# Five projections as unsplit fp32 in four column groups, k-outer, and two adaLN chunks as vector sums

## The chip, the cores and the metric

The kernel runs on the eight cores of one Trainium2 chip. Seven cores hold 74 rows each of a 512-row prompt and 15 rows ahead of them, one core the 32 rows of a sample; every core reads all the weights. The metric is the device time of the slowest core in microseconds. One profiled execution serves for the rows below; it is core 1's, the slowest.

## What is computed

Two layers of an encoder, in fp32:

```
h = rmsnorm(x) * (1 + scale0) + shift0         # shift, scale, gate = silu(c) @ w_ada + b_ada
z = h @ w_in                                   # q, k, v, cq, ckv, kpe, gate
o = concat(differential attention (8 heads), latent attention (8 heads)) * silu(gate)
x = x + gate0 * (o @ w_out_att)                # product "out"
h = rmsnorm(x) * (1 + scale1) + shift1
u, pg = h @ w_in_pool                          # products "u" and "pg"
d = trailing means of u (4 windows) - u
m = d @ w_grp (4 groups of 512) * scale        # product "grp"
x = x + gate1 * ((m * silu(pg)) @ w_out_pool)  # product "pout"
y = rmsnorm(x)
```

A core computes the last five products for M = 89 rows. Their weights are 2048 x 2048 each, those of `grp` four times 512 x 512.

## The kernel before

**Units.** All weights lie in memory as units of 128 x 1024 fp32 (0.5243 MB), 439 of them, in the order in which a planner (`build_schedule`) writes its steps. SyncE loads them in that order (line 691) into 13 slots `w_raw`; it waits until the earlier unit of a slot is used up. Every engine walks through the same list of steps, each with its own queue in that order, so a step that waits holds up whatever its engine has behind it. A unit of the five products holds two k-tiles of 128 rows by 512 columns.

**Split products.** ScalarE rounds a unit to fp32r (`w_hi`, line 1021), VectorE subtracts (`w_lo`, line 1194), and TensorE (helper `mm`, line 762) adds three matmuls for each k-tile, high by high, high by low and low by high, with the 89 rows as the stationary side and 512 weight columns moving, into one PSUM bank for a chunk of 512 columns. The rows are split as well (`og_hi`/`og_lo`, `h1_hi`/`h1_lo`, `d_hi`/`d_lo`, `y_hi`/`y_lo`). Splitting runs ahead by four units (`LEAD`). A chunk goes through all its k-tiles before the next one begins (in `out`, the first four parts of chunks 0 to 2 go ahead, then the rest).

**adaLN.** Twenty-four chunks of 512 columns of `w_ada`, eight units each. Eleven chunks are `ada`: TensorE multiplies unsplit fp32 by `cond32` in four column groups of 32 (four matmuls of 256 columns, each into its own 32 partitions). Thirteen are `vada`: VectorE multiplies a unit's halves by a column of the conditioning vector and adds them up (lines 1207 and 1210), and TensorE sums over partitions later (`modT`). The list `by_vector` holds nine items for a `vada` chunk, eight units and one `expand`.

**Stages.** The first 150 us or so are adaLN and the keys; the wide stage (K, V, latents, with q and gates between) ends at some 480 us, with a share `VADA_EARLY` of `by_vector` in it. The attention follows: 16 heads, each with scores, maximum (`most`), exponentials, normalisation (`norm`), transposes (`turned`) and `values`. In it `fill` is called three times in each of 18 turns and takes an item (of `by_vector`, 51 in all here) from `pending` (the latent queries), `by_vector` and `later` (the sub-norm of the first eight heads, then units of `out`). After the last `uv` unit come 20 units of `out` with the gated sums (`sum`, `square_x`), `norm1` with two `ada` chunks (16 units), and `u`, `pg`, `grp` group by group, with `pool` and `yT` between, then `pout`, `final` and the store. GpSimd loads `x` in the attention, pool state and scales at `norm1`, and the last norm's weights at `pout`.

## Time and profile before

| | us |
|---|---|
| median of 3 runs | 926.01 (925.96 to 927.77) |
| profiled execution, whole | 918.68 |
| its span, slowest core (1) | 917.1 |
| spans of the eight cores | 906.0 to 917.1 |

| engine | busy us | share of span |
|---|---|---|
| TensorE matmul | 767.6 | 84 % |
| VectorE | 593.5 | 65 % |
| ScalarE | 355.6 | 39 % |
| GpSimd | 24.1 | 3 % |

The DMA queues move 247.62 MB, 270 GB/s over the span. A row of a group gives the line and engine, the operation, what it writes and reads, the shape, then the busy time, the mean of one, and the idle time before it with what ended it. Matmuls overlap, so the busy time of one group is that of its union, not the sum of the durations. The granted clock of TensorE is 1.0 or 0.5 of 2.4 GHz; a stretch shows the mean.

### The profile page before, as it was taken

Reading aid. Unit: us, or ns where it says so; the run is one execution under the profiler, and the core shown is the slowest. Engines: PE = TensorE matmul, PEld = TensorE weight load, DVE = VectorE, ACT = ScalarE, POOL = GpSimd, SP = SyncE. Lnnn points to the kernel's source line nnn. Section 1 sums busy time; section 2 is a strip of 40 time slices with the busy share of each in tenths; the row PEclk is TensorE's granted clock in tenths of the full one; section 3 lists DMA queues with packets and bytes.
Section 4 is the critical chain, followed back from the end, with each engine's and each line's share of the span. In section 5 each row is a group of like instructions: output and inputs, shape, how many; then the busy total and the mean of one; then the engine's idle time right before and its main releaser. Section 6 shows DMA issues by size and latency. Waiting matters only on the chain.

```text
span 917.1 us, 12902 instructions; the slowest of 8 cores (906.0 to 917.1 us)
## 1 busy us (share of the span) xinstructions
PE 767.6 (84%) x4026; PEld 554.2 (60%) x4026; DVE 593.5 (65%) x873; ACT 355.6 (39%) x497; POOL 24.1 (3%) x49
## 2 busy tenths in 40 slices
PE   0568889799899869999986598977999869999995
PEld 0126557577677647766854387666787546777663
DVE  3252342556787686696856755767788457888886
ACT  3121211333334424334212223223336447777773
POOL 2000000200000000000001000000000000000000
PEclk9968998899999979989998667988999879999998
DMA  8999999999999757977967455544679999999992
GB/s 223 320 337 325 328 311 307 297 290 265 315 335 296 267 180 230 329 238 260 302 227 239 140 194 200 178 130 143 219 252 336 323 341 333 330 336 331 334 347 110
DMA packets 68051, 247.62 MB, mean 270 GB/s; under 512 B 8504, under 2 KB 8580, under 8 KB 67032
## 3 DMA queue, kind: packets, MB, share of 16 engines
q1 hardware_dynamic: 64752, 235.12, 77.7%
q0 software_dynamic: 3232, 11.68, 4.7%
q8 instruction: 34, 0.56, 0.2%
q14 instruction: 33, 0.27, 0.1%
HBM read 244.93 MB, written 1.84 MB: 269 GB/s over the span
## 4 chain that ended last, share of the span: by engine, by line
PE 59%; DVE 14%; DMA 11%; issue 7%; ACT 5%; SPq 2%; DVEq 1%; ACTq 0%
PE banks L762 58%; DMA w_raw<-in_weights 11%; DVE vada L1210 5%; DVE w_lo L1194 3%; ACT w_hi L1021 2%; SPq L691 1%; PE banks L774 1%; ACT pd L1106 1%; DVE xT L1263 1%; DVE pd L1377 1%; DVE st L1344 0%; ACT h_hi L1081 0%; DVE st L1341 0%; ACT banks L1056 0%; DVE ckv_p L1287 0%
## 5 line engine op out<-in xcount | busy, mean ns | idle before, releaser
L1194 DVE TENSOR_TENSOR w_lo<-w_raw,w_hi 128x1024 fp32r<-128x1024 f32 x233 | 278.4, 1222 | 100.4 <-ACT w_hi L1021 96.7
L1021 ACT ACTIVATE w_hi<-w_raw 128x1024 fp32r<-128x1024 f32 x233 | 240.7, 1055 | 172.5 <-PE banks L762 85.9
L1210 DVE SCALAR_TENSOR_TENSOR vada<-w_raw,cond,vada 128x512 f32<-128x512 f32 x195 | 146.2, 749 | 15.1 <-issue 0.8
L762 PE MATMUL banks<-h_hi,w_hi 128*128 128x512 f32 (+1 forms) x336 | 137.3, 409 | 14.2 <-DVE w_lo L1194 14.2
L762 PE MATMUL banks<-h_hi,w_lo 128*128 128x512 f32 (+1 forms) x336 | 134.3, 400 | 0.0
L762 PE MATMUL banks<-h_lo,w_hi 128*128 128x512 f32 (+1 forms) x336 | 134.3, 400 | 0.0
L762 PE MATMUL banks<-w_hi,h_hi 128*89 128x512 f32 x240 | 99.5, 414 | 14.6 <-DVE w_lo L1194 10.5
L762 PE MATMUL banks<-w_raw,cond 128*32 128x256 f32 x704 | 60.0, 469 | 54.4 <-DMA w_raw<-in_weights 39.9
L762 PE MATMUL banks<-w_hi,h_lo 128*89 128x512 f32 x240 | 97.0, 404 | 0.0
L762 PE MATMUL banks<-w_lo,h_hi 128*89 128x512 f32 x240 | 96.9, 404 | 0.0
L762 PEld LDWEIGHTS banks<-h_hi,w_hi 128*128 128x128 f32 (+1 forms) x336 | 64.7, 193 | 38.0 <-issue 23.3
L762 PEld LDWEIGHTS banks<-h_hi,w_lo 128*128 128x128 f32 (+1 forms) x336 | 64.2, 191 | 15.3
L762 PEld LDWEIGHTS banks<-h_lo,w_hi 128*128 128x128 f32 (+1 forms) x336 | 64.8, 193 | 14.2
L762 PEld LDWEIGHTS banks<-w_raw,cond 128*32 128x32 f32 x704 | 21.5, 124 | 85.3 <-issue 79.2
L762 PEld LDWEIGHTS banks<-w_hi,h_hi 128*89 128x89 f32 x240 | 38.5, 160 | 35.2 <-issue 20.9
L762 PEld LDWEIGHTS banks<-w_hi,h_lo 128*89 128x89 f32 x240 | 38.4, 160 | 19.3 <-issue 1.6
L762 PEld LDWEIGHTS banks<-w_lo,h_hi 128*89 128x89 f32 x240 | 38.5, 161 | 15.7 <-issue 1.3
L1223 DVE TENSOR_TENSOR mod<-banks,c_biasT 128x4 f32<-128x4 f32 x24 | 3.9, 161 | 64.7 <-PE banks L762 64.4
L762 PE MATMUL banks<-pt,ckv_p 128*128 128x178 f32 x160 | 30.0, 351 | 10.6 <-ACT pt L1120 10.6
L762 PE MATMUL banks<-ckvT,qlp 128*89 128x272 f32 x128 | 33.9, 410 | 4.2 <-ACT oT L1123 2.2
L762 PEld LDWEIGHTS banks<-pt,ckv_p 128*128 128x128 f32 x160 | 28.9, 218 | 11.3 <-issue 11.1
L762 PEld LDWEIGHTS banks<-ckvT,qlp 128*89 128x89 f32 x128 | 20.5, 163 | 13.9 <-issue 5.7
(230 smaller groups left out, 838.8 us busy)
## 6 DMA issues: line engine op xcount, KB each, us to landing
w_raw<-in_weights SPq DMA_DIRECT2D x439, 512.0 KB, 8.4
xT<-in_xT SPq DMA_DIRECT2D x4, 1024.0 KB, 14.5
v_p<-in_given_v POOLq DMA_DIRECT2D x5, 512.0 KB, 27.2
kT<-in_given_k POOLq DMA_DIRECT2D x4, 544.0 KB, 14.4
given_c<-in_given_c POOLq DMA_DIRECT2D x1, 1024.0 KB, 20.5
x<-in_x_rows POOLq DMA_DIRECT2D x1, 712.0 KB, 6.6
scale_b<-in_scale_pool POOLq DMA_DIRECT2D x1, 712.0 KB, 11.5
gfin_b<-in_gfin POOLq DMA_DIRECT2D x1, 712.0 KB, 10.2
```

The costliest lines, as they stand in the source:

```text
L691: sp.dma_start(raw[:, s.slot], i["weights"][s.unit]).then_inc(raw_in[s.slot], 16)
L762: return pe.matmul(out, lhsT, rhs, start=start, stop=stop)
L774: m = pe.transpose(dst[0:width, q * n_rows:(q + 1) * n_rows], src[:, q * width:(q + 1) * width], c["ident"][0:n_rows, 0:n_rows])
L1021: act.activation(hi[:, w.high], raw[:, w.slot], ACT.Copy).then_inc(w_upper, 1)
L1106: ins = act.activation(halves(pd[0:M, f.buffer, e, 0:NK]), PS[0:M, 2 * e:2 * e + 2, 0:HALF], ACT.Exp, bias=t[:, 2 + e:3 + e], scale=DIFF_S ...
L1194: dve.tensor_tensor(lo[:, w.slot], raw[:, w.slot], hi[:, w.high].bitcast(F32), ALU.subtract).then_inc(w_lower, 1)
L1210: dve.scalar_tensor_tensor(out=acc, in0=w, scalar=cond[:, k:k + 1], in1=acc, op0=ALU.mult, op1=ALU.add).then_inc(vada_sum, 1)
L1223: dve.tensor_tensor(mod[:, which, ks], PS[:, s.bank, 0:4], c["biasT"][:, which, ks], ALU.add).then_inc(free, 1)
L1263: dve.scalar_tensor_tensor(out=xT[:, k], in0=row_mask[:], scalar=mod[:, 0, k:k + 1], in1=xT[:, k], op0=ALU.mult, op1=ALU.add).then_inc(x_s ...
L1377: mine.after(dve.reciprocal(rso, rso))
```

## The change

The five products are no longer split: TensorE multiplies the loaded fp32 units directly with unsplit rows (`oT`, `h1`, `d`, `y`). Their 89 rows are cut into blocks of 32, 32 and 25. A `round` is four matmuls of 512 columns in four column groups: the three blocks of one of the chunks 0 to 2 for one k-tile, into partitions 0 to 95 of that chunk's bank, and one block of the fourth chunk, into partitions 96 to 127 of one of the same three banks. Forty-eight rounds make a product of 2048 columns (12 for `grp`). The order is k-outer: all four chunks go on together, over three banks. A unit is now one k-tile by 1024 columns, two chunks; the number of units is the same. In `out` and `pout` the last three k-tiles run chunk by chunk (`STAGGER`), in `grp` all of them.

The first 39 rounds of `out` enter `later`: one at each `fill` and two more in each of the last two turns, the rest behind the attention's list. Twenty-four of the 48 need only the first eight heads; the others enter as the `uv` units come. The two `ada` chunks at `norm1` become `vada`. `VADA_EARLY` goes from 0.55 to 0.45 of a list of 135 items instead of 117; the last chunk (`LATE_VADA`) is taken one unit every third round of `out` and `u`, the others in the wide stage and the attention. The sum of the fourth chunk is three operations, since its blocks lie in three banks. `u`, `pg` and `grp` each finish for all columns before the next one begins; their results leave PSUM at `u_out`, `pg_out` and `y_row`. During the last part of the attention and the tail one row bank (5) serves `modT` and `uv`. The store of the pool rows and the load of the last norm's weights are issued after `u` and `pg`.

```diff
+BLOCKS = -(-M // TW)
+COLUMN_KINDS = ("out", "u", "pg", "grp", "pout")
+COLUMN_BANKS = {"out": (2, 3, 6), "u": (0, 1, 5), "pg": (2, 3, 6), "grp": (0, 1, 5), "pout": (2, 3, 6)}
+STAGGER = {"out": 3, "u": 0, "pg": 0, "grp": 4, "pout": 3}
+LATE_VADA = 1
-SPLIT_KINDS = ("K", "V", "C", "P", "q", "cq", "gate", "out", "u", "pg", "grp", "pout")
+SPLIT_KINDS = ("K", "V", "C", "P", "q", "cq", "gate")
-         "uv": 1, "out": 8, "u": 8, "pg": 8, "grp": 2, "pout": 8}
+         "uv": 1, "out": 32, "u": 32, "pg": 32, "grp": 8, "pout": 32}
-VADA_EARLY = 0.55
+VADA_EARLY = 0.45
...
+    def round_(kind, k, c, fourth_k, fourth_b):
+
+        for key in ((kind, k, c // 2), (kind, fourth_k, 1)):
+            if key not in found.column_unit:
+                part = len([u for u in found.column_unit if u[0] == kind])
+                s = unit(kind, key[2], part)
+                s.k = key[1]
+                found.column_unit[key] = s
...
+        n_k = PARTS[kind] // 2
+        if c == 1:
+            found.column_unit[kind, k, 0].done = n.done
+        if c == 2:
+            found.column_unit[kind, k, 1].done = n.done
...
+    def rounds(kind):
+
+        n_k = PARTS[kind] // 2
+        even = n_k - STAGGER[kind]
+        own = [(k, c) for k in range(even) for c in range(3)] + [(k, c) for c in range(3) for k in range(even, n_k)]
+        fourth = [(k, b) for k in range(n_k) for b in range(BLOCKS)]
+        return [lambda o=o, f=f: round_(kind, *o, *f) for o, f in zip(own, fourth)]
...
-    for n_a, a in enumerate(late[FIRST:-2]):
+    for n_a, a in enumerate(late[FIRST:]):
...
+            at = 3 * (HEADS + s.x - 2)
+            for go in output[at:min(at + 6, 3 * (KT - STAGGER["out"]))]:
+                later.insert(0, go)
...
-            for p in range(4):
-                for j in range(2):
-                    later.append(lambda j=j, p=p: unit("out", j, p))
+            later.append(one_row_bank)
+            later.extend(output[:3 * HEADS])
             later.reverse()
...
-    ada_even = [len(by_vector) / fills, 0.5]
+    ada_even = [(len(by_vector) - 9 * LATE_VADA) / fills, 0.5]
...
-            take(output, 2)
-    take(pending, len(pending))
-    take(by_vector, len(by_vector))
-
-    def gate_rows_of(a, p, at):
-
-        if p == at:
-            found.turn["gateb", a] = lane("gateb", 7, chunk=a)
-
-    def sums_of(kind, j, p, at=0):
-
-        if j and p == at:
-            add("sum", what=kind, chunk=j - 1)
-        elif j and p == at + 2:
-            add("square_x", what=kind, chunk=j - 1)
-
-    def last_sums_of(kind):
-        add("sum", what=kind, chunk=3)
-        add("square_x", what=kind, chunk=3)
+            take(later, 2)
...
+    take(by_vector, len(by_vector) - 9 * LATE_VADA)
...
+    def column(items, between, at=0):
+
+        for n_r, go in enumerate(items[at:]):
+            go()
+            if n_r % 3 == 2 and by_vector:
+                take(by_vector, 1)
+                if not by_vector:
+                    expand(late[-1])
+            for also in between.get(at + n_r, ()):
+                also()
...
+    even = 3 * (KT - STAGGER["out"])
+    between = {even + j + (j == 3): [lambda j=j: gate_rows(GATE0[j])] for j in range(4)}
+    between[3 * KT - 6] = [lambda: sums("out", 0)]
+    between[3 * KT - 3] = [lambda: sums("out", 1)]
+    column(output, between, even)
+    sums("out", 2)
+    sums("out", 3)
...
-    for go in chunk_units("ada", late[-2]):
-    expand(late[-2])
+    column(rounds("u"), {2: [lambda: lane("h1T", 7, j=2)], 5: [lambda: lane("h1T", 4, j=3)]})
+    add("u_out")
+    column(rounds("pg"), {3 * g + 3: [lambda g=g: lane("pool", 4, g=g)] for g in range(4)})
+    add("pg_out")
+    column(rounds("grp"), {3: [lambda: add("y_row", g=0)], 6: [lambda: lane("yT", 7, g=0)], 7: [lambda: add("y_row", g=1)],
...
+    column(rounds("pout"), between)
+    sums("pout", 2)
+    sums("pout", 3)
...
+                    tasks = [(3, s.fourth[0], s.fourth[1], BLOCKS, s.fourth[1])]
+                    tasks += [(s.own[1], s.own[0], b, b, s.own[1]) for b in range(BLOCKS)]
+                    for chunk, k, b, tile, bank in tasks:
+                        t = PLAN.column_unit[s.what, k, chunk // 2]
+                        rows = slice(TW * b, min(TW * b + TW, M))
+                        at = 4 * chunk + k if s.what == "grp" else k
+                        dst = PS[TW * tile:TW * tile + rows.stop - rows.start, COLUMN_BANKS[s.what][bank], :]
+                        m = mm(dst, by_rows[s.what][:, at, rows], raw[:, t.slot, chunk % 2 * COL:(chunk % 2 + 1) * COL], k == 0, k == n_k - 1)
+                    m.then_inc(unit_done, 1)
...
+                    for q in range(4):
+                        k = 4 * s.j + q
+                        ins = dve.tensor_scalar(h1[:, k], PS[:, s.lane, q * M:(q + 1) * M], aff[:, 1, k:k + 1], mod[:, 2, k:k + 1],
+                                                ALU.mult, ALU.add)
+                    ins.then_inc(lane_free[s.lane], 1)
...
-                    dve.tensor_tensor(stage[0:M, s.chunk % 2], PS[0:M, t.bank, :], gate_b[:, layer, cs], ALU.mult).then_inc(x_gated, 1)
-                    dve.wait_ge(x_gated, 4 * layer + s.chunk + 1)
+                    for rows, src in pieces(s.what, s.chunk):
+                        dve.tensor_tensor(stage[rows, s.chunk % 2], src, gate_b[rows, layer, cs], ALU.mult).then_inc(x_gated, 1)
...
+            src = w[s.k * P:(s.k + 1) * P, j * UNIT:(j + 1) * UNIT]
```

## Rows read from the trace of the kernel before

**Rows 1.** the page, part 2: the span in 40 slices of 22.9 us

```profile
DMA  8999999999999757977967455544679999999992
GB/s 223 320 337 325 328 311 307 297 290 265 315 335 296 267 180 230 329 238 260 302 227 239 140 194 200 178 130 143 219 252 336 323 341 333 330 336 331 334 347 110
```

**Rows 2.** stretches: length; busy us by engine; TensorE clock; DMA share; GB/s

```profile
275.00:480.00 205.00, 184.65 (x820) 138.65 (x818) 145.41 (x222) 72.59 (x107) 0.00 (x0) 0.96 0.78 260
480.00:580.00 100.00, 75.63 (x416) 59.12 (x417) 63.45 (x127) 25.35 (x65) 3.99 (x7) 0.73 0.58 189
580.00:640.00 60.00, 47.43 (x249) 38.92 (x249) 44.34 (x90) 18.53 (x33) 0.53 (x1) 0.89 0.48 150
640.00:686.00 46.00, 45.67 (x259) 37.16 (x258) 34.39 (x61) 15.49 (x22) 0.00 (x0) 0.99 0.67 225
686.00:901.00 215.00, 198.16 (x1007) 134.40 (x1007) 166.67 (x172) 147.03 (x172) 3.09 (x6) 0.96 0.99 333
901.00:917.10 16.10, 5.52 (x24) 3.42 (x22) 7.58 (x12) 3.40 (x6) 0.00 (x0) 0.79 0.14 41
```

**Rows 3.** groups by line, 686 to 901 us: busy us, mean ns | idle before

```profile
L1194 DVE TENSOR_TENSOR w_lo<-w_raw,w_hi 128x1024 fp32r<-128x1024 f32 x121 | 144.0, 1222 | 33.3 <-ACT w_hi L1021 30.6 <-DVE pg L1447 0.5 <-issue 0.4
L1021 ACT ACTIVATE w_hi<-w_raw 128x1024 fp32r<-128x1024 f32 x120 | 124.6, 1056 | 30.1 <-DMA w_raw<-in_weights 15.8 <-PE banks L762 13.8
```

**Rows 4.** the chain that ended last, shares by line: 480:580, 580:640, 640:686

```profile
by line: PE banks L762 58.8%; issue 8.1%; DVE vada L1210 7.5%; ACT pd L1106 5.3%; DVE st L1341 3.9%; PE banks L774 3.1%; DVE v_p L1285 1.4%; ACT L1106 1.3%; DVE pd L1353 1.1%; ACT pt L1120 1.0%; PE banks L904 0.8%; DVE st L1344 0.7%; ACT ql
...
by line: PE banks L762 32.8%; DVE vada L1210 19.0%; issue 17.1%; DVE pd L1377 8.0%; DVE st L1344 6.1%; ACT pm L1110 2.1%; DVE w_lo L1194 2.0%; DVE oT L1378 2.0%; ACT og_hi L1136 1.5%; ACT pt L1120 1.5%; DVE st L1345 1.0%; DVE pd L1370 0.9%;
...
by line: PE banks L762 97.4%; PE banks L774 2.5%; issue 0.7%
```

**Rows 5.** loads of weights issued by SyncE, 480 to 685.9 us and after

```profile
L691 SPq DMA_DIRECT2D w_raw<-in_weights x72: 327/328/383, 479.8 to 685.8; - x72
...
L691 SPq DMA_DIRECT2D w_raw<-in_weights x129: 327/328/3454, 685.8 to 887.0; - x129
```

**Rows 6.** timeline, TensorE: start us, us, line, tile, shape; split matmuls of out

```profile
699.19 0.39 PE L762 MATMUL banks<-w_lo,og_hi 128*89 128x512 f32 x1
699.42 0.40 PE L762 MATMUL banks<-w_hi,og_lo 128*89 128x512 f32 x1
```

**Rows 7.** groups by line, TensorE, 494.4 to 496.1 us: unsplit fp32 at full clock

```profile
L762 PE MATMUL banks<-w_raw,cqT 128*89 128x512 f32 x5 | 2.3, 598 | 0.0
```

**Rows 8.** timeline, TensorE: adaLN in four column groups at full clock

```profile
719.46 3.66 PE L762 MATMUL banks<-w_raw,cond 128*32 128x256 f32 x64
```

**Rows 9.** groups by line, TensorE, 727 to 733 us: the same at half clock

```profile
L762 PE MATMUL banks<-w_raw,cond 128*32 128x256 f32 x40 | 4.4, 627 | 0.0
```

**Rows 10.** groups by line, VectorE, 480 to 686 us

```profile
L1210 DVE SCALAR_TENSOR_TENSOR vada<-w_raw,cond,vada 128x512 f32<-128x512 f32 x85 | 63.7, 749 | 6.0 <-issue 0.4 <-DVE mod L1223 0.2
L1194 DVE TENSOR_TENSOR w_lo<-w_raw,w_hi 128x1024 fp32r<-128x1024 f32 x15 | 18.3, 1223 | 3.7 <-ACT w_hi L1021 3.5
...
L1207 DVE TENSOR_SCALAR vada<-w_raw,cond 128x512 f32<-128x512 f32 x5 | 2.4, 487 | 0.1
```

**Rows 11.** timeline, VectorE: sums of two units

```profile
597.45 1.60 DVE L1210 SCALAR_TENSOR_TENSOR vada<-w_raw,cond,vada 128x512 f32<-128x512 f32 x2
...
599.32 1.61 DVE L1210 SCALAR_TENSOR_TENSOR vada<-w_raw,cond,vada 128x512 f32<-128x512 f32 x2
```

**Rows 12.** timeline, VectorE: the norm between the layers, first and last step

```profile
720.13 0.69 DVE L1404 TENSOR_TENSOR stage<-banks,gate_b 89x512 f32<-89x512 f32 x1 [3.60 <-PE banks L762]
...
726.33 0.53 DVE L1429 TENSOR_TENSOR h_t<-banks,aff 128x356 f32<-128x356 f32 x1 [1.56 <-PE banks L774]
```

**Rows 13.** timeline, all engines: the end

```profile
906.12 0.40 PE L762 MATMUL banks<-w_hi,y_lo 128*89 128x512 f32 x1
906.76 0.69 DVE L1404 TENSOR_TENSOR stage<-banks,gate_b 89x512 f32<-89x512 f32 x1 [2.75 <-PE banks L762]
...
912.67 2.31 SPq L694 DMA_DIRECT2D out_y<-x  x4
```

More of the change, by code:

```diff
@@ L354, in fill @@
         take(later, 1)
-    output = [lambda p=p: unit("out", 2, p) for p in range(4)]
-    output.reverse()
+    output = rounds("out")
     add("pads")
@@ L395, in build_schedule, with gate_rows @@
+    take(by_vector, len(by_vector) - 9 * LATE_VADA)
     take(later, len(later))
-    take(output, len(output))
+    if not by_vector:
+        expand(late[-1])
+    n.attention = False
     unit("uv", HEADS // 2 - 1)
-    for j in range(4):
-        if j == 1:
-            expand(late[-3])
-        first = 0 if j == 3 else 4
-        for p in range(first, 8):
-            unit("out", j, p)
-            gate_rows_of(GATE0[j], p, first)
-            sums_of("out", j, p, first)
-    last_sums_of("out")
+    def gate_rows(a):
+        found.turn["gateb", a] = lane("gateb", 7, chunk=a)
@@ new lines, in column, with sums @@
+    def column(items, between, at=0):
[3 more added lines that the diff above has]
+                take(by_vector, 1)
+                if not by_vector:
+                    expand(late[-1])
+            for also in between.get(at + n_r, ()):
+                also()
+    def sums(kind, c):
+        add("sum", what=kind, chunk=c)
+        add("square_x", what=kind, chunk=c)
+    even = 3 * (KT - STAGGER["out"])
+    between = {even + j + (j == 3): [lambda j=j: gate_rows(GATE0[j])] for j in range(4)}
@@ L446, in build_schedule @@
+    add("y_row", g=2)
+    add("y_row", g=3)
+    between = {6 * j + 8: [lambda j=j: gate_rows(GATE1[j])] for j in range(4)}
+    between[2] = [lambda: lane("yT", 7, g=2)]
+    between[5] = [lambda: lane("yT", 4, g=3)]
+    between[3 * KT - 6] = [lambda: sums("pout", 0)]
+    between[3 * KT - 3] = [lambda: sums("pout", 1)]
+    column(rounds("pout"), between)
+    sums("pout", 2)
+    sums("pout", 3)
     add("final")
@@ L647, in program @@
         for s in UNITS:
-            if (s.kind in ROW_KINDS or s.kind in ("out", "pout")) and s.last:
+            if s.kind in ROW_KINDS and s.last:
                 row_last[s.kind, s.chunk] = s
@@ L656, in rows_out, with pieces, gated @@
             return row_free[s.bank], s.row_turn + 1
+        def pieces(kind, chunk):
+            banks = COLUMN_BANKS[kind]
+            if chunk < 3:
+                return [(slice(0, M), PS[0:M, banks[chunk], :])]
+            blocks = [(TW * b, min(M - TW * b, TW)) for b in range(BLOCKS)]
+            return [(slice(at, at + n), PS[TW * BLOCKS:TW * BLOCKS + n, banks[b], :]) for b, (at, n) in enumerate(blocks)]
+        def gated(layer, chunk):
+            return (3 + BLOCKS) * layer + (chunk + 1 if chunk < 3 else 3 + BLOCKS)
         def lane_out(s):
@@ L745, in _ @@
                     pool.dma_start(scale_b[:], i["scale_pool"].to_broadcast((M, D))).then_inc(late_in, 16)
[L746 removed]
+                elif s.kind == "u_out":
+                    pool.wait_ge(u_rows, 3)
+                    pool.wait_ge(u_fourth, BLOCKS)
                     at = HALO + NP - STATE - OWN * (PROMPT_CORES - 1)
@@ L1022, in _ @@
                     split_next += 1
-                if s.unit is not None and s.last and s.kind not in ("vada", "K", "out", "pout", "uqr", "uv", "grp"):
+                if s.unit is not None and s.last and s.kind not in ("vada", "K", "uqr", "uv", *COLUMN_KINDS):
                     act.wait_ge(unit_done, s.done)
@@ L1195, in _ @@
                     split_next += 1
-                if s.unit is not None and s.last and s.kind in ("K", "cq", "uqr", "uv", "grp"):
+                if s.unit is not None and s.last and s.kind in ("K", "cq", "uqr", "uv"):
                     dve.wait_ge(unit_done, s.done)
```

287 lines of the change are left out of this document (125 added, 162 removed).

## The prediction, written before the changed kernel ran

> **What bounds the kernel now.** I read the 40 slices first, their DMA and GB/s lines [rows 1]. The DMA line stands at 9 up to slice 13, falls to between 4 and 7 in the middle of the run, and is back at 9 for the last ten slices but one, at 310 to 350 GB/s. The stretches say the same in numbers [rows 2]: from 480 to 686 us, the attention, the DMA engines are busy for 0.48 to 0.67 of the time; from 686 to 901 us, in which the five products run, they are busy for 0.99 of it at 333 GB/s, and after 901 us only the outputs are left. The weights are loaded by SyncE in one fixed order into 13 slots, each freed when its unit is used up. SyncE issues 72 unit loads in the attention and 129 afterwards [rows 5]. So the reader is to see two regimes. In the tail TensorE is busy too (198 of 215 us), and VectorE and ScalarE split every weight into two halves (167 and 147 us busy, 144 and 125 of it in the splits, [rows 2, 3]), but the pipe from memory is full there as well: 333 GB/s is 0.5243 MB in 1.574 us, while the six split matmuls of a unit take 6 x 0.23 = 1.38 us [rows 6]. TensorE is the engine on the chain, with memory hardly faster behind it. In the attention it is the other way round: memory waits for slots, slots wait for TensorE and VectorE. There the chain goes through TensorE for 59 %, 33 % and 97 % of three stretches, and through the adaLN sums of VectorE (line 1210) for 7.5 % and 19 % of the first two [rows 4].
>
> **What a unit costs TensorE afterwards.** An unsplit fp32 matmul of 512 columns took 0.43 us at the full granted clock: five of them ran in 2.3 us, of which the last takes 0.6 [rows 7]. Matmuls in four column groups run side by side: 64 matmuls of 256 columns were done in 3.66 us, sixteen groups of four, 0.23 us each at most [rows 8]. At the half clock ten such groups took 4.4 us, 0.44 each [rows 9]. The new round is four matmuls of 512 columns, so twice that: 0.46 us at the full clock, 0.88 at the half. A unit is one and a half rounds: 0.69 us or 1.32 us. Both are below the 1.574 us in which it can be loaded. What TensorE, VectorE and ScalarE lose in the tail (121 splits by 1.22 us on VectorE, 1.06 on ScalarE, [rows 3]) is therefore worth nothing by itself there: the loads cover it. The tail becomes loading alone, and only what moves bytes, or moves its beginning, counts.
>
> By the Trainium skill, "FP8 and Floating Point Precision", section "TensorE Precision Notes", true fp32 takes four passes through the array, where 512 columns in 0.43 us are two at 2.4 GHz. By that rule a round would take 0.85 us and 1.7 us at the half clock, and the tail at the half clock would be bound by TensorE; the trace of this kernel disagrees, and the third rival below holds what is left of it.
>
> **The terms**, against the profiled execution (918.68 us; span 917.1, 1.6 around it).
> (a) *Bytes out of the tail.* When the calls of `fill` are over, the kernel before has 20 units of `out`, 16 of adaLN (two chunks by TensorE) and 104 of the pool layer left besides the last `uv`: 140. Twelve `out` units are done by then, and 12 afterwards too (16 rounds, k = 0 to 5), so 20 + 104 are left again, and of the adaLN 8 (LATE_VADA = 1 chunk): 132. Eight units less at 1.574 us: -12.6 us. This is the surest term.
> (b) *Before the attention.* The vector sums are 117 list items before, 135 after (13 and 15 chunks of 8 units and one expansion). The wide stage takes 28 x 0.55 x 117/27 = 66 items, then 28 x 0.45 x 135/27 = 63: three units fewer. A unit holds VectorE for 1.87 us, from one start to the next [rows 11], and from 275 to 480 us VectorE is busy 145 of 205 us, the DMA 0.78 [rows 2]. Between 0 and -5.6 us; I take -3, as neither is full.
> (c) *In the attention* 51 items become 63 over 51 places: 45 units (90 operations, [rows 10]) become 56. Eleven units by 1.87 us are 20.6 us of VectorE, in the queue in which the row maximum, the normalisation and the copies of every softmax stand; TensorE's scores of the next head wait for the exponentials, these for the maximum. VectorE is busy 142 of 206 us there, so some of it finds gaps. Between 0 and +20.6. The nearest row is what these sums cost the chain now: 7.5 % of 100 us and 19 % of 60 us, 19 us for some 36 units, 0.5 us each, so +6 for eleven; two sums in one place stand behind each other, so I take +8.
> (d) *The same stretch loses the splits and half the work of `out`.* Twelve units of 1.38 us become 16 rounds of 0.46 us: 16.5 - 7.4 = 9.1 us of TensorE, from some 635 to 686 us, where the chain is 97 % TensorE [rows 4]; 15 splits (18.3 us of VectorE, [rows 10], and nearly as much of ScalarE) go as well. Next late is the softmax chain of the last heads, which passes VectorE and ScalarE and gets the new sums. Between 0 and -12; I take -6.
> (e) *The slot window at the change of regime.* The 23 rounds after the attention free a unit in 0.69 us, not 1.38, so loading is at its full rate a little sooner: one unit, -1.6 (between +3, if the sums hold slots longer, and -5).
> (f) *The norm between the layers.* TensorE has no work from the last `out` round until h1: one more load and sum on VectorE (1.6 + 1.8), the gated sums of two chunks (six operations of 0.69 us where two stood), then the chain that now runs from 720.1 to 726.3 us, from the sum to the first h1 [rows 12]: some 13 us. Thirteen slots hold 13 x 1.574 = 20 us of loads, so this is hidden; without that cover it would cost up to the 13 us. The same holds for the wait for the y rows after pg. The loads that GpSimd issues (pool state, final weights) stay in the tail; none is taken off.
> (g) *The end.* Today 16 us lie between the last weights and the end [rows 2]: splits and products up to 906.5, then sum, square, root, scaling, store [rows 13]. Afterwards three rounds (1.3 to 2.6 us) instead of 5.5, and two chunks to sum instead of one, one of them in three pieces (+0.69 x 4 = 2.8). -1 (-3 to +1).
> Sum: -12.6 - 3 + 8 - 6 - 1.6 - 1 = -16.2 us. 918.7 becomes 902.5; the median of the runs is 926.0, 7.3 us above the profiled execution, and I take the difference over as it is: 910 us.
>
> **The rivals.**
> 1. *Slower or no change: the sums take the attention.* Place: VectorE's queue between the maximum and the normalisation. Price: all of (c), +20.6, with (d) hidden behind it, since a chain through VectorE doesn't feel TensorE's relief: -12.6 + 20.6 - 1.6 = +6, 932 us. It decides from the point at which more than two thirds of the added 20.6 us reach the chain. For it: 19 % of the chain from 580 to 640 us is already these sums [rows 4]. Against it: VectorE idles 64 of 206 us.
> 2. *The attention gets shorter by all of (d), and the sums fall into gaps*: -12.6 - 5 + 3 - 12 - 3 = -30, 896 us. For it: 97 % TensorE in the last stretch. Against it: that stretch is 46 us of which a fifth is `out`.
> 3. *TensorE becomes the bound.* If the four groups ran one after the other, or in twice the passes at the half clock, a unit would take 1.5 x 4 x 0.43 = 2.6 us; 132 units by 2.6 - 1.57 are +136 us, 1060 us. The rows 7 to 9 speak against both, but for 256 columns and one moving row group only.
>
> **How the numbers follow.** The forecast (901 to 921) has 0.64, rival 1 0.14 (it ends between 922 and 935; a quarter of it within the band of no change), rival 2 0.19 (892 to 900), rival 3 0.03. The full ends of the bounds lie at -38 and +12, but they would all have to fall on one side. The range 893 to 923 takes in the forecast, nearly all of rival 2 and the edge of rival 1. A measurement of this kernel tells 0.2 % (1.9 us) from no change. Faster: 0.64 x 0.97 + 0.19 = 0.81; same 0.05; slower 0.14.
>
> **What will show it.** In the tail: DMA share at 0.99 or more, some 330 GB/s, TensorE's busy share down, its waits ended by the weights' DMA, split lines gone; four matmuls of a round starting together and rounds 0.43 or 0.87 us apart. The tail from the last `fill` to the last load should take 12 to 15 us less. In the attention: 56 units of sums, their share of the chain above today's, and its end within 8 us of today's 686. I am wrong if the loads stop in the norm (slots held too long), if the attention ends 12 us later or earlier, or if the rounds are further apart than 1.05 us, which is where a unit takes as long as its load.

## The result, and the profile after

The changed kernel takes 914.3 us (median, 912.6 to 915.6) where the kernel before takes 926.9 beside it (926.0 to 928.6): a ratio of 0.9861, 95 % interval 0.9837 to 0.9885, 12.6 us faster. Forecast were 910 us, 16 us faster; the measured time lies inside the forecast's range of 893 to 923 us.

The profiled execution of the changed kernel took 912.58 us, its slowest core a span of 911.0. Three lines of its page, part 2, for [rows 1]:

```profile
PEclk9987998899999989999987577888999889999997
DMA  8999999999998868988958576646699999999991
GB/s 218 314 330 324 326 321 312 308 291 247 301 329 294 263 199 279 308 295 283 320 184 238 143 248 210 186 121 211 192 294 331 323 296 341 324 334 310 344 332 50
```

The last slices but one are full as before, and the 17 slices from the 14th on, the end of the wide stage and the attention, add up to 118 tenths on the DMA line where they added up to 104 before. The same stretches as in [rows 2], cut where this run's stages begin:

```profile
466.00:580.00 114.00, 86.00 (x469) 67.31 (x467) 77.45 (x157) 26.94 (x70) 3.98 (x7) 0.72 0.68 211
580.00:640.00 60.00, 46.44 (x225) 38.02 (x225) 42.06 (x85) 12.99 (x23) 0.53 (x1) 0.86 0.53 162
640.00:680.00 40.00, 40.00 (x284) 25.66 (x286) 24.72 (x54) 3.00 (x7) 0.00 (x0) 1.00 0.80 251
680.00:718.00 38.00, 36.46 (x320) 13.95 (x316) 7.09 (x15) 3.09 (x6) 0.00 (x0) 1.00 1.00 326
718.00:737.00 19.00, 8.33 (x52) 2.82 (x46) 10.23 (x24) 6.21 (x12) 1.58 (x3) 0.64 1.00 299
737.00:893.00 156.00, 143.58 (x1281) 45.55 (x1284) 15.63 (x30) 11.36 (x20) 1.51 (x3) 1.00 0.98 322
893.00:911.00 18.00, 4.29 (x40) 1.21 (x32) 9.30 (x16) 4.38 (x10) 0.00 (x0) 0.71 0.12 37
```

In the tail VectorE is busy 16 of 156 us and ScalarE 11, where they were busy 0.78 and 0.68 of the time: the splits are gone. TensorE is still busy 144 of 156 us, which the forecast did not have. The row from 718 to 737 us is the norm: TensorE 8 of 19 us at a granted clock of 0.64, the DMA engines at 1.00 all the same. The chain by line, for [rows 4], from 466 to 580, 580 to 640, 640 to 680 and 737 to 893 us:

```profile
by line: PE banks L789 43.7%; DVE vada L1274 16.6%; issue 11.2%; DVE st L1405 6.8%; ACT pd L1172 3.8%; DVE pd L1417 2.0%; PE banks L801 2.0%; DVE st L1408 1.3%; DVE v_p L1349 1.2%; ACT L1172 1.1%; ACT qlp L1162 1.0%; DVE vada L1271 0.9%; PE
...
by line: PE banks L789 31.1%; DVE vada L1274 27.8%; issue 14.6%; DVE pd L1441 8.0%; DVE st L1408 4.9%; ACT pm L1176 2.7%; DVE oT L1442 2.0%; DVE vada L1271 1.7%; ACT pt L1186 1.5%; DVE pd L1434 0.9%; DVE st L1420 0.9%; DVE lam_w L1277 0.8%;
...
by line: PE banks L789 93.6%; PE banks L801 4.0%; DVE vada L1274 1.9%; issue 1.1%; DVE ol L1429 0.1%; DVEq L1428 0.1%; DVEq L1273 0.1%
...
by line: PE banks L789 52.1%; DMA w_raw<-in_weights 43.9%; issue 1.3%; PE banks L801 1.2%; DVE vada L1274 0.9%; DVE h L1481 0.7%; DVE lam_w L1277 0.0%; SPq L717 0.0%; DVEq L1273 0.0%; DVEq L1478 0.0%; DVEq L1276 0.0%
```

The sums (vada) have risen on the chain from 7.5 and 19.0 % to 16.6 and 27.8 %; the third stretch is TensorE's, as before; and the tail's chain is now half TensorE, 44 % the landing of weights.

**Stages.** The table below has one line for each kernel of this study. Its stage times come from the profiled run, in us; for each end of a stage the median over the eight cores is taken, and a stage is the difference of two of them: when the wide stage ends (the last product of its last unit P), how long from there to the end of the attention (last product with the latent values), from there to the last landing of a weight unit, and from there to the end; then how many of the 439 units had not landed when the attention ended, and the tail's time by that number.

```
kernel           ratio to before [95 %]     wide  attention  tail   rest  units left  us each
before           1                          473.1   199.5    222.1  15.5    135        1.645
after (changed)  0.9861 [0.9837, 0.9885]    465.4   211.4    213.5  18.0    128        1.668
after_again      0.9866 [0.9846, 0.9886]    462.5   211.0    211.7  17.9    128        1.654
products_alone   1.0025 [0.9995, 1.0056]    475.9   197.5    225.3  17.5    135        1.669
adaln_alone      1.0110 [1.0075, 1.0144]    462.9   220.0    228.7  15.6    126        1.815
late0            0.9915 [0.9882, 0.9949]    462.2   218.5    209.1  18.4    120        1.743
late0_slots      0.9824 [0.9783, 0.9864]    463.7   219.6    199.0  18.0    120        1.658
norm_first       0.9850 [0.9819, 0.9881]    461.7   211.2    211.0  17.9    128        1.648
norm_early35     1.0009 [0.9994, 1.0023]    465.0   221.7    209.8  18.0    127        1.652
more_slots       0.9832 [0.9809, 0.9856]    462.5   209.8    211.4  18.0    128        1.652
norm_slots       0.9849 [0.9826, 0.9873]    463.8   211.3    210.9  17.9    128        1.648
half_columns     0.9833 [0.9805, 0.9861]    462.7   211.3    211.2  17.5    128        1.650
half_bytes       0.9721 [0.9699, 0.9744]    463.0   211.0    188.9  27.1    128        1.476
short_sums       0.9639 [0.9603, 0.9675]    463.0   190.4    210.8  18.7    127        1.660
```

The profiled execution of before is a quick one (918.7 us, its median 926.0), and the sum of its stages, 910.2, is only 1.9 us above that of the changed kernel, 908.3. So the stages are better compared between products_alone and the changed kernel run again beside the later variants: the former takes as long as the kernel before (1.0025), and its profiled run is an ordinary one.

### The profile page after: what moved, and what is told of

The parts are those of the page before. It is cut to its first block, busy times and chain, and to the rows that moved or that the text cites. A ratio compares the mean times of both kernels' runs of the same rounds, so it can differ in the third digit from the quotient of the medians.

```text
span 911.0 us, 13622 instructions; the slowest of 8 cores (904.0 to 911.0 us)
## 1 busy us (share of the span) xinstructions
PE 750.5 (82%) x4722; PEld 471.7 (52%) x4722; DVE 459.0 (50%) x783; ACT 214.7 (24%) x348; POOL 24.1 (3%) x49
## 4 chain that ended last, share of the span: by engine, by line
PE 54%; DMA 19%; DVE 14%; issue 6%; ACT 4%; SPq 2%; DVEq 1%; ACTq 0%
PE banks L789 53%; DMA w_raw<-in_weights 19%; DVE vada L1274 6%; DVE w_lo L1258 1%; PE banks L801 1%; SPq L718 1%; ACT w_hi L1087 1%; DVE st L1405 1%; DVE stage L1459 1%; DVE xT L1327 1%; DVE pd L1441 1%; DVE st L1408 0%; ACT pd L1172 0%; ACT h_hi L1147 0%; ACT banks L1122 0%
## 5 line engine op out<-in xcount | busy, mean ns | idle before, releaser
L1274 DVE SCALAR_TENSOR_TENSOR vada<-w_raw,cond,vada 128x512 f32<-128x512 f32 x225 | 168.7, 750 | 21.6 <-DMA w_raw<-in_weights 4.1
L1258 DVE TENSOR_TENSOR w_lo<-w_raw,w_hi 128x1024 fp32r<-128x1024 f32 x97 | 116.1, 1222 | 61.0 <-ACT w_hi L1087 60.3
L1087 ACT ACTIVATE w_hi<-w_raw 128x1024 fp32r<-128x1024 f32 x97 | 101.1, 1057 | 148.3 <-PE banks L789 83.0
L789 PE MATMUL banks<-w_raw,h 128*32 128x512 f32 (+1 forms) x768 | 87.6, 608 | 6.3 <-DMA w_raw<-in_weights 5.4
L789 PE MATMUL banks<-w_hi,h_hi 128*89 128x512 f32 x112 | 46.6, 416 | 12.6 <-DVE w_lo L1258 12.6
L789 PEld LDWEIGHTS banks<-w_raw,h 128*32 128x32 f32 (+1 forms) x768 | 23.8, 109 | 63.7 <-issue 63.1
L789 PE MATMUL banks<-w_raw,oT 128*32 128x512 f32 (+1 forms) x384 | 44.8, 596 | 1.2 <-DMA w_raw<-in_weights 1.2
L789 PE MATMUL banks<-w_lo,h_hi 128*89 128x512 f32 x112 | 45.1, 403 | 0.0
L789 PE MATMUL banks<-w_hi,h_lo 128*89 128x512 f32 x112 | 45.0, 402 | 0.0
L789 PE MATMUL banks<-w_raw,y 128*32 128x512 f32 (+1 forms) x384 | 43.6, 594 | 1.2 <-DMA w_raw<-in_weights 0.9
## 6 DMA issues: line engine op xcount, KB each, us to landing
scale_b<-in_scale_pool POOLq DMA_DIRECT2D x1, 712.0 KB, 12.6
```

The lines of the kernel that those rows point to most:

```text
L789: return pe.matmul(out, lhsT, rhs, start=start, stop=stop)
L1087: act.activation(hi[:, w.high], raw[:, w.slot], ACT.Copy).then_inc(w_upper, 1)
L1258: dve.tensor_tensor(lo[:, w.slot], raw[:, w.slot], hi[:, w.high].bitcast(F32), ALU.subtract).then_inc(w_lower, 1)
L1274: dve.scalar_tensor_tensor(out=acc, in0=w, scalar=cond[:, k:k + 1], in1=acc, op0=ALU.mult, op1=ALU.add).then_inc(vada_sum, 1)
```

## The experiments

**The two halves.** My theory after the result was that loads pace the tail, so that the gain is that of the units that left it; the rival, that it is the products' new form.

```diff
 # products_alone: new rounds; two adaLN chunks on TensorE at the norm, as before
-VADA_EARLY = 0.45
+VADA_EARLY = 0.55
-LATE_VADA = 1
+LATE_VADA = 0
-    for n_a, a in enumerate(late[FIRST:]):
+    for n_a, a in enumerate(late[FIRST:-2]):
...
     add("norm1")
+    for go in chunk_units("ada", late[-2]):
+        go()
```

> The five last products take the new form, but the two adaLN chunks stay on TensorE at the norm and the share of the sums in the wide stage stays at 0.55, as in the kernel before. Theory A (the stretch after the attention is paced by the landing of its weights, and the gain came from the 16 units that left it): the products bring little by themselves, since they load the same units; what is left is the six split units of the attention that go, so 926.9 less 0 to 6 us, 921 to 927. Theory B (the gain is that of the products, whose rounds spare TensorE, VectorE and ScalarE their splits): 912 to 917, nearly the whole gain. If the rounds are dearer than the split passes where the loads don't hide them, it comes out above 927.

```diff
 # adaln_alone: the kernel before, split products kept
-VADA_EARLY = 0.55
+VADA_EARLY = 0.45
+LATE_VADA = 1
...
             unit("out", j, p)
+            if p % 2 and by_vector:
+                take(by_vector, 1)
...
-    for go in chunk_units("ada", late[-2]):
-        go()
```

> The kernel before, with the split products kept, where only the two adaLN chunks leave the norm for the vector sums (share in the wide stage 0.45, one chunk's units between those of the first product of the tail). Theory A (paced by landing): the tail loses up to 16 units of 1.574 us, 8 of them net of the chunk that is left late, the wide stage three; the attention gains some 15 units at about 1 us beside the splits that stay there. 926.9 - 12.6 - 3 + 11 to 15 = 922 to 926; and the norm now has nothing to hide it, which costs up to 8 us: 922 to 934. Theory B (the products are the gain): 927 to 937, no gain or a loss. Together the two halves tell whether the change is a sum of its parts.

Products alone: 1.0025, no change. AdaLN alone: 1.0110, 10 us slower. Both together: 13 us faster. By these ratios the two halves come to 929 and 937 us beside the 926.9 of the first runs, at or above the upper ends of both theories. So neither theory holds as I put it: the halves need each other. The chain by line and the busy times (columns as in [rows 2]) from 684 to 745 us, the end of `out` and the norm, show how; first of products_alone, then of adaln_alone:

```profile
by line: PE banks L794 63.2%; DMA w_raw<-in_weights 32.3%; SPq L723 3.9%; issue 2.0%; DVE mod L1292 0.3%; SPq L722 0.2%; DVEq L1284 0.0%
...
684.00:745.00 61.00, 48.81 (x452) 20.61 (x448) 10.34 (x24) 9.96 (x20) 1.58 (x3) 0.85 0.95 306
```

```profile
by line: PE banks L758 44.0%; issue 16.5%; DVE w_lo L1190 15.8%; DVE vada L1206 11.8%; DVE stage L1400 3.4%; ACT w_hi L1017 1.8%; DVE x L1402 1.3%; ACT stage L1140 1.2%; DVE ol L1361 0.9%; ACT gate_b L1062 0.7%; DVE oT L1384 0.4%; DVE lam_w
...
684.00:745.00 61.00, 45.48 (x219) 32.63 (x217) 47.35 (x65) 27.35 (x35) 0.00 (x0) 0.92 0.87 295
```

With the products alone VectorE has nearly nothing to do here (10 of 61 us), and the chain runs through landings (32 %): its spare time buys nothing, as 135 units are left to load. With the adaLN change alone fewer are left (126), but VectorE is busy for 47 of 61 us with splits and sums in one queue, the two are 28 % of the chain, the DMA share falls to 0.87, and each unit left costs 1.815 us in place of 1.65. From the last latent value product to the last product of `out` (again medians of the cores) it takes 54.9 us, where the kernel before takes 36.5 and the changed kernel 39.9. The larger loss is in the attention: 220.0 us, 20.5 more than before. Counted by their starts within the attention (medians of the cores), the units of sums there are 45 before and 57 with the adaLN change alone, so each of the twelve costs 1.7 us, nearly all the time that a unit holds VectorE [rows 11]. With the new products as well the attention takes 211.0 us; how much of these 9 us is the splits on VectorE and ScalarE, and how much the work of `out` on TensorE, no run separates.

**What paces the tail.** Half the bytes, or half the columns, of u, pg and pout:

```diff
 # half_bytes
-sp.dma_start(raw[:, s.slot], i["weights"][s.unit]).then_inc(raw_in[s.slot], 16)
+n_w = UNIT // 2 if s.kind in ("u", "pg", "pout") else UNIT
+sp.dma_start(raw[:, s.slot, 0:n_w], i["weights"][s.unit][:, 0:n_w]).then_inc(raw_in[s.slot], 16)
 # half_columns, for each matmul of a round (dst and moving weights alike)
+n_c = COL // 2 if s.what in ("u", "pg", "pout") and 0 < k < n_k - 1 else COL
```

> The changed kernel where each of the 96 units of u, pg and pout loads only its first 512 columns, half its bytes; the rounds work on whatever lies in the rest of the slot, so their results are not the reference's. Theory A (loads pace the tail at 1.574 us a unit, and a round takes TensorE 0.86 us, 1.29 us a unit): the 96 units fall to the rounds' 1.29, 27 us less: 885 to 891. The forecast's price of a round (0.46 us, 0.69 a unit): loads of 0.79 us pace on, 75 us less: 838 to 850. Theory P (TensorE paces the tail already): within 3 us of the changed kernel, 911 to 917.

> The changed kernel where the rounds of u, pg and pout, but for the first and the last of each column group, move 256 of their 512 columns; half of those sums is left out, all loads stay. Theory A (loads pace): only what is done after the last landing and the pile of units behind the norm get shorter, 2 to 6 us: 908 to 912. Theory P (TensorE paces the tail): 126 rounds less half of 0.86 us each, 54 us less: about 860.

> The changed kernel as it is, for comparison on the same chip with the variants beside it: 0.984 to 0.989 of the kernel before, as in its first runs.

Stretch 740 to 880 us (columns as in [rows 2]) of the changed kernel, of half_bytes and of half_columns:

```profile
740.00:880.00 140.00, 132.29 (x1160) 41.55 (x1156) 10.80 (x16) 11.37 (x20) 1.51 (x3) 0.99 1.00 329
```

```profile
740.00:880.00 140.00, 139.13 (x1268) 44.11 (x1260) 14.14 (x21) 12.81 (x24) 1.51 (x3) 1.00 0.62 188
```

```profile
740.00:880.00 140.00, 98.58 (x1180) 46.05 (x1184) 12.17 (x22) 11.38 (x20) 1.51 (x3) 0.91 1.00 329
```

With half the columns TensorE does 99 us of work in place of 132, the DMA stays at 1.00 and 329 GB/s, and the time falls by 0.3 % (0.9833 against 0.9866, the intervals overlap): loads pace the tail. With half the bytes the DMA share falls to 0.62 and TensorE is full (139 of 140 us); the gain is 1.4 %, 13 us, not the 27 of theory A and far from the 75 of a round of 0.46 us. There TensorE waits for no load, so its price is read directly from the groups by line of half_bytes, 730 to 893 us (busy us, mean ns | idle before):

```profile
L790 PE MATMUL banks<-w_raw,h 128*32 128x512 f32 (+1 forms) x768 | 85.2, 601 | 1.0 <-DVE h L1482 1.0
L790 PE MATMUL banks<-w_raw,y 128*32 128x512 f32 (+1 forms) x384 | 42.6, 594 | 0.0
```

96 rounds in 85.2 us and 48 in 42.6: 0.89 us each, 1.33 us a unit. Medians of the cores from the first round of u to the last of pout are 150.6 us here and 163.9 in the changed kernel. TensorE's margin behind the loads is thus 13 us, 8 %.

**The norm and the slots.** One variant moves the late chunk behind the norm; one leaves no chunk late; three add seven slots from u on (in space that is free by then) to the changed kernel and to these two.

```diff
 # norm_first
-            if n_r % 3 == 2 and by_vector:
+            if n_r % 3 == 2 and by_vector and not at:
...
     add("norm1")
+    take(by_vector, 2)
 # late0, late0_slots
-LATE_VADA = 1
+LATE_VADA = 0
 # more_slots, norm_slots, late0_slots
+EXTRA_SLOTS = 7
...
-        slot = n.unit % SLOTS
+        if kind == "u" and n.tail is None:
+            n.tail = n.unit
+            n.order = [*range(SLOTS, SLOTS + EXTRA_SLOTS)] + [(n.unit + a) % SLOTS for a in range(SLOTS)]
+        slot = n.unit % SLOTS if n.tail is None else n.order[(n.unit - n.tail) % len(n.order)]
```

> The changed kernel with the late chunk moved: none of its units stands ahead of the sums of the first product; two stand behind the norm's steps on VectorE and ahead of the transposed rows, the others in the rounds of u. Theory A (TensorE waits 16 us for the norm, and the loads run out of free slots within that wait): the sums start some 1.7 us earlier, and two slots come free within the wait; what is lost of the loads there is some 2 us, which come back: 911 to 914. Theory E (the wait is covered by the slots, nothing of it shows in the end): 914 to 916. If the two units hold the transposed rows up by their 3.7 us: 916 to 918.

> The changed kernel with no adaLN chunk left for the tail: all 15 chunks of sums are done by the end of the attention. Theory A: eight loads of 1.574 us leave the landing-paced tail (-12.6) and eight units more at some 1.0 us (11 us longer over some 11 units between before and after) come to the attention (+8): 914.3 - 4.6, 908 to 912; the sums of the first product are no longer queued behind the last chunk, up to -2 more. Theory C (the attention is paced by VectorE, each unit costs its whole 1.87 us): -12.6 + 15 = 915 to 918. Theory D (the late units are hidden in a stretch that TensorE paces): +8, 920 to 923.

> The changed kernel with seven more slots for weights from the first unit of u on (four in the space of the upper halves of the splits, three in space that the attention's keys leave), nothing else. Theory S (after the last round of out the loads fill up the 13 slots and then stop until the norm lets u begin, so the tail lasts longer than its 128 loads of 1.574 us, 201.5, by 10 us): with 20 slots the loads run through the norm; the last landing comes 5 to 10 us earlier, and TensorE, which has about 14 us to spare in the tail, takes it up: 900 to 906 where the changed kernel has 909.7 on this chip. Theory T (TensorE's own rounds and the norm pace the tail, the slots don't matter): 908 to 911.

> The same seven slots on top of the kernel whose late chunk stands behind the norm. Theory S: the norm's start 1.7 us earlier now reaches the end as well, 1 to 2 us faster than with the slots alone, 898 to 905. Theory T: as the norm moved alone, 907 to 910.

> No chunk is left late (as in late0) and the seven slots more hold weights from the first unit of u on. In late0 the tail loaded 120 units at 1.74 us each, where the changed kernel took 1.65 for 128: its slots were full at the norm, no load was issued from 725.3 to 741.0 us, and the landings stood still from 731 to 746. Theory S (the bytes that leave the tail count only as far as the slots carry the loads over the norm): 120 units by 1.65 are 198 us where late0 took 209, so 11 us less than late0's 915.0, but no earlier than TensorE's own 150 us of rounds behind the norm allow, which is about the same: 904 to 907, a little under the changed kernel's 909.7. Theory T (TensorE paces the tail there, the slots don't matter): 913 to 916.

norm_first, more_slots and norm_slots are where the changed kernel is (0.9850, 0.9832, 0.9849 against 0.9866, intervals overlapping), and the tail is 1.65 us a unit in all of them. For norm_first the ratio doesn't tell theory A from E; what speaks against A is the changed kernel's own stretch at the norm, 718 to 737 us, where the DMA engines stay at 1.00: the loads do not stop there. For the slots the landings say that they don't matter here (211.4 us of tail against 211.7), as theory T had it, though not for its reason, as half_columns shows that TensorE does not pace the tail; and more_slots' 906.5 us lie between the two forecasts. My theory S had read the tail's 10 us above 128 x 1.574 as a stall; the tail loads at 329 GB/s, with other transfers among them, and its units land 1.65 us apart, not 1.574. Whether the 0.3 % of more_slots are real these intervals do not settle.

late0 is 0.9915, slower than the changed kernel by 0.5 % (the intervals meet at their ends): 8 units fewer in the tail, and it gets only 2.6 us shorter, while the attention gets 7.5 us longer. Theory A's price in the attention (+8) came, its gain in the tail (-12.6) did not. Here the slots do matter. Two stretches over the norm (columns as in [rows 2]), of late0 and of late0_slots:

```profile
724.00:732.00 8.00, 2.05 (x20) 0.39 (x12) 5.40 (x10) 2.17 (x6) 0.00 (x0) 0.76 0.92 324
732.00:740.00 8.00, 4.15 (x24) 2.00 (x28) 2.57 (x10) 4.05 (x6) 1.58 (x3) 0.50 0.60 170
```

```profile
724.00:732.00 8.00, 2.34 (x24) 0.52 (x16) 5.51 (x9) 2.17 (x6) 0.00 (x0) 0.79 1.01 315
732.00:740.00 8.00, 3.86 (x20) 1.83 (x24) 2.75 (x11) 4.04 (x6) 1.58 (x3) 0.50 1.02 290
```

With 13 slots SyncE issues no load from 726.3 to 741.0 us on this core, the DMA share falls to 0.60 and 170 GB/s; with 20 it stays at 1.02. The tail of late0_slots is 199.0 us, 120 units by 1.658, as theory S said (198). Bytes that leave the tail count only while free slots carry the loads over the norm: the changed kernel's 13 do that with 128 units left, and not with 120. late0_slots has the lowest ratio of all complete kernels, 0.9824, but its interval overlaps that of the changed kernel: no variant is shown to beat it.

**What a unit of sums costs.**

```diff
 # norm_early35 (on norm_first)
-VADA_EARLY = 0.45
+VADA_EARLY = 0.35
 # short_sums: steps after the first of a chunk, chunks 7 to 13 (the 56 units of the attention)
+n_c = 64 if k and 7 <= s.nth <= 13 else COL
```

> The kernel with the late chunk behind the norm, and the sums' share in the wide stage at 0.35 in place of 0.45: 12 units of sums go from the wide stage to the attention. Between the kernels before and after, three units fewer shortened the wide stage by 8 us, and 15 more lengthened the attention by 12 us, 0.8 us each. Theory F (the wide stage pays over 2 us for each unit, the attention 0.8): -24 + 10, 14 us faster than with 0.45. Theory G (the wide stage pays the 1.574 us of the load, the attention up to the sums' 1.87 once VectorE has no gaps left): -19 + 10 to 22, from 9 us faster to 3 us slower. Theory H (the wide stage's 8 us were something else, the units are hidden there): 10 to 20 us slower.

> The changed kernel where the sums of the adaLN chunks that lie in the attention (8 of 15 chunks, some 60 of 120 units) work on 64 of 512 columns after the first of their sixteen steps; the rest of the sums is left out, all loads stay. It takes some 75 us of work from VectorE in 211 us of attention. Theory C (the sums stand in the softmax's way on VectorE, each unit costs about the 0.8 us that the 15 added ones cost): up to 48 us less, by TensorE's busy time in the attention at most some 40: 870 to 890. Theory I (the sums fill gaps, and the 12 us came from the order of the loads): 905 to 911.

norm_early35 is 1.0009, 15 us slower than norm_first (0.9850): theory H. Its 12 units make the attention 10.5 us longer and the wide stage no shorter (465.0, 461.7 with 0.45). short_sums (it came to seven chunks, 56 units) takes 889 us by its ratio, the dear end of theory C, and theory I falls: the attention is 20.6 us shorter. VectorE is the engine relieved and TensorE the one that fills up. Two stretches (columns as in [rows 2]) of the changed kernel, run again, and of short_sums:

```profile
466.00:580.00 114.00, 85.22 (x479) 64.81 (x480) 81.08 (x165) 28.10 (x74) 3.99 (x7) 0.78 0.69 215
580.00:640.00 60.00, 47.16 (x236) 37.81 (x238) 39.91 (x80) 11.54 (x19) 0.53 (x1) 0.86 0.53 162
```

```profile
466.00:580.00 114.00, 95.40 (x510) 73.32 (x506) 59.17 (x185) 31.34 (x78) 3.85 (x7) 0.73 0.74 236
580.00:640.00 60.00, 55.54 (x342) 41.95 (x342) 28.43 (x91) 10.50 (x19) 0.53 (x1) 0.97 0.62 201
```

The sums are not gone in short_sums, only shorter. Groups by line, VectorE, 463 to 674 us of the changed kernel, run again, and 463 to 654 us of short_sums (busy us, mean ns | idle before):

```profile
L1274 DVE SCALAR_TENSOR_TENSOR vada<-w_raw,cond,vada 128x512 f32<-128x512 f32 x108 | 81.0, 750 | 8.8 <-DVE mod L1287 0.5 <-issue 0.4 <-DVE aff L1290 0.3
```

```profile
L1275 DVE SCALAR_TENSOR_TENSOR vada<-w_raw,cond,vada 128x64 f32<-128x64 f32 (+1 forms) x108 | 31.9, 296 | 8.8 <-DVE mod L1288 0.5 <-issue 0.4 <-DVE aff L1291 0.3
```

That is 49 us less work on VectorE, so each of these us cost the attention 0.42 us. In proportion, a whole unit (two operations of 750 ns) costs some 0.6 us on the mean; this is an estimate, as no run takes all of a unit's work away. The last units cost more. Counted as above, the attention holds 45 units in products_alone, 58 in the changed kernel, 64 in late0 and 71 in norm_early35: 13 more cost 13.5 us, 6 more 7.5 (late0), and 13 more 10.5 (norm_early35 against norm_first), 0.8 to 1.25 us each.

## Why the prediction came out near, point by point

The total was right to 4 us because terms that were off went both ways, and that was luck. So the attention became 11.9 us longer, but ended only 4.2 us later (676.8 against 672.6 us), within the 8 us of the forecast, because the wide stage had ended 7.7 us earlier, outside the bound for it.

**What a unit costs TensorE: wrong, by a factor of two.** The step "five of them ran in 2.3 us ... The new round is four matmuls of 512 columns, so twice that: 0.46 us" took recorded instructions for matmuls. The `uqr` product has four matmuls in the code (two units with two blocks of 128 rows each); the trace of before, by instructions that read cqT, has eight (durations min/median/max in ns, first and last start):

```profile
L762 PE MATMUL banks<-w_raw,cqT x8: 592/606/1155, 491.4 to 495.8; 128*89 128x512 f32 x8
```

So an fp32 matmul is two recorded instructions, of 0.43 us at 512 columns. The 64 of [rows 8] are 32 matmuls, the 40 of [rows 9] 20. A round is twice 0.43, 0.86 us at the full clock. The 0.89 measured above are means: those of u and pg include the first rounds of u at the half clock, and those of pout, all at the full clock, the end of the last matmul before each break (592 ns long, where the next one starts after 429). The rule that the forecast set aside, four passes for true fp32 in the Trainium skill's "FP8 and Floating Point Precision", "TensorE Precision Notes", gave 0.85 as an estimate; the runs agree with it at 0.86, and the sentence that the trace disagrees was the mistake. The conclusion drawn from the price, that the tail becomes loading alone, survives, but with 8 % to spare (half_bytes) instead of 56. Rival 3's 2.6 us a unit is what the rounds would take at the half clock, 1.5 x 1.72; it did not come, as the granted clock was 0.64 on the mean from 718 to 737 us, around the norm, and 1.00 from 737 to 893.

**(a) Bytes out of the tail, -12.6: right in size.** Seven units left the tail (135 to 128) where eight were forecast, at 1.65 us and not 1.574: 11.6 us. The tail shortened by 13.6 us against products_alone (by 8.6 in the first pair of profiles). The price was too low, in part because 333 GB/s is all that the DMA engines moved there, and of the 71.6 MB from 686 to 901 us 69.4 were on the queue of the weights. What I had not seen is the condition: VectorE must be free of the splits (the tail of adaln_alone got 6.6 us longer, though nine units had left it), and the slots must reach over the norm (late0).

**(b) The wide stage, -3 (0 to -5.6): outside its bounds.** It ended 7.7 us earlier in the first pair, 13.4 against products_alone, for three units fewer. The chain by line from 346 to 462 us and the busy times of that stretch, of before and of the changed kernel:

```profile
by line: PE banks L762 66.5%; DVE vada L1210 9.7%; issue 8.8%; DVE w_lo L1194 7.5%; ACT w_hi L1021 2.7%; PE banks L774 2.0%; ACT stage L1034 0.5%; DVE vada L1207 0.4%; DVE gT L1328 0.4%; DVEq L1209 0.3%; DVE lam_w L1213 0.3%; ACT lam_w L103
...
346.00:462.00 116.00, 108.49 (x488) 82.78 (x486) 84.43 (x125) 42.28 (x47) 0.00 (x0) 0.97 0.84 278
```

```profile
by line: PE banks L789 95.7%; PE banks L801 3.5%; ACT stage L1100 0.5%; issue 0.3%; ACT lam_w L1102 0.2%; ACTq L1090 0.0%; ACTq L1098 0.0%; ACTq L1101 0.0%
...
346.00:462.00 116.00, 114.82 (x542) 88.45 (x541) 88.08 (x134) 42.12 (x44) 0.00 (x0) 1.00 0.87 291
```

Before, sums and splits (vada, w_lo, w_hi) were 20 % of the chain and TensorE stood for 7.5 of 116 us; afterwards TensorE is 96 % of it. The bound took the price of a sum for VectorE's time alone; by the chain, what counted was TensorE waiting for splits behind sums. The gain belongs to the adaLN half: the stage ends at 462.9 us in adaln_alone, at 475.9 in products_alone. With 12 units fewer still there was nothing more to gain. Why three units give more than their own 5.6 us is not settled by these runs.

**(c) and (d), +8 and -6: the direction right, each off.** products_alone shows (d) by itself: 199.5 to 197.5 us, -2.0, in profiles whose cores spread over 6 us. With rounds of 0.86 us at the full clock 16 of them take 13.8 us where the twelve split units took 16.5: 2.7 saved, not 9.1. The added sums, (c), then cost 13.5 us. The net was forecast at +2 and came at +11.9 (199.5 to 211.4). Rival 1's price for the sums, 20.6, was not reached, but its point of two thirds (13.7) nearly was; a gain was left because (b) paid more than its bound. In the other order the same two terms look different: beside the splits (adaln_alone) the sums cost 20.5 us, rival 1's price, and the products then give 9.0 back. So the terms don't add up one by one, and only their net is a fact of the change.

**(e) The slot window, -1.6**, can't be told apart from (a) in these runs.

**(f) The norm: hidden, as forecast, at its limit.** The timeline of all engines at the norm, from the last rounds of `out` to the first of u (start us, us, engine, line; [idle before <- released by]); they answer to [rows 12]:

```profile
717.61 1.46 PE L789 MATMUL banks<-w_raw,oT 128*32 128x512 f32 x12
...
718.28 1.60 DVE L1274 SCALAR_TENSOR_TENSOR vada<-w_raw,cond,vada 128x512 f32<-128x512 f32 x2
...
720.23 0.69 DVE L1459 TENSOR_TENSOR stage<-banks,gate_b 89x512 f32<-89x512 f32 x1 [0.16 <-issue]
...
721.74 2.14 DVE L1459 TENSOR_TENSOR stage<-banks,gate_b 32x512 f32<-32x512 f32 x3
...
726.08 1.28 ACT L1207 ACT_TABLE_LOAD   x1 [0.59 <-DVE ss L1466]
...
727.93 2.56 ACT L1212 ACTIVATE pg<-x,ss 89x512 f32<-89x512 f32 x4 [0.35 <-DVE ss L1468]
...
728.80 1.44 PE L801 MATMUL banks<-c_ident,pg 89*128 89x89 f32 x8 [9.72 <-ACT pg L1212]
729.74 2.31 DVE L1481 TENSOR_SCALAR h<-banks,aff,mod 128x89 f32<-128x89 f32 x8 [1.90 <-PE banks L801]
...
731.19 4.49 PE L789 MATMUL banks<-w_raw,h 128*32 128x512 f32 x20 [0.95 <-DVE h L1481]
```

The last unit's sum stands ahead of the products' sums on VectorE (718.28), the fourth chunk is three pieces of 0.7 us (721.74), then root, scaling, transposes; TensorE waits 9.7 us for the scaled rows, 12.1 us pass between `out` and u, and the loads run on at 299 GB/s. norm_first did not shorten the norm (12.6 us between `out` and u) but began it earlier: u starts 50.4 us after the attention's end in place of 52.0, and that changed nothing measurable.

**(g) The end, -1: +2.5 instead.** From the last landing to the end it takes 18.0 us, 15.5 before. The rounds that are left take 4.2 us, not 1.3 to 2.6: five of them end after the last landing where three were forecast, and each takes 0.86 us, the upper of the two prices. The three pieces of the fourth chunk's sum were foreseen, and take 2.1 us. The end of the changed kernel, for [rows 13]:

```profile
892.79 4.50 PE L789 MATMUL banks<-w_raw,y 128*32 128x512 f32 x40
...
897.56 0.69 DVE L1459 TENSOR_TENSOR stage<-banks,gate_b 89x512 f32<-89x512 f32 x1 [1.09 <-PE banks L789]
...
899.07 2.14 DVE L1459 TENSOR_TENSOR stage<-banks,gate_b 32x512 f32<-32x512 f32 x3
...
901.32 0.69 DVE L1461 TENSOR_TENSOR x<-x,stage 89x512 f32<-89x512 f32 x1
...
906.52 2.31 SPq L721 DMA_DIRECT2D out_y<-x  x4
```

## What to carry to other kernels

Count the instructions of one known matmul in the trace before pricing it: a duration per recorded instruction is no price per matmul. A stage that is paced by loads gives nothing for relieving an engine, and an engine that is full gives nothing for fewer loads. Where one edit frees an engine and the other puts work on it, as here VectorE, try the two together before dropping either (+0.25 %, within the noise, and +1.1 % alone, -1.4 % together). The price of work put into another engine's gaps depends on what is already there: some 0.6 us a unit of sums on the mean (an estimate), 0.8 to 1.25 us for the last ones, 1.7 us beside the splits.

## What the runs showed of the hardware

Four 512-column fp32 matmuls in four column groups ran side by side, 0.86 us from the start of one round to the next at the full clock and 0.89 us a round on the mean, with eight recorded instructions for each round. TensorE was busy with them for 132 of 140 us while the loads ran at 329 GB/s. TensorE's granted clock fell to 0.50, the lower of its two levels, while it waited for the norm, and the first rounds of u ran at it (changed kernel, run again; columns as in [rows 2]):

```profile
724.00:732.00 8.00, 5.67 (x28) 2.26 (x32) 3.94 (x12) 2.72 (x5) 0.65 (x2) 0.50 1.04 280
732.00:740.00 8.00, 7.54 (x72) 3.01 (x68) 4.05 (x12) 0.00 (x0) 0.00 (x0) 0.99 0.99 291
```

Seven more slots did not bring the last landing forward while the DMA engines were full: 1.652 us a unit with 20 slots, 1.654 with 13.
